# First norm of a two-layer backbone: scale products and sum of squares on TensorE, first pair's units by channel tile

## The diff under test

- The first norm's scale (8 tiles of w_mod) is no longer formed on VectorE. Its weights come untransposed as scale_in (8 loads of 512 KB), and TensorE multiplies them with the two conditioning columns, 8 fp32 matmuls of two columns a tile, into PSUM. Two of the 36 VectorE pieces are gone; the rest keep their places in the loops, numbered two lower.
- The conditioning vectors come as one 8 KB row; TensorE copies them to all partitions by four matmuls against a row of ones, and ScalarE applies SiLU from PSUM. Before, they came broadcast by a 1 MB DMA.
- The sum of squares: eight accumulating fp32 matmuls, no longer seven VectorE additions and one matmul.
- Coefficients are formed by pairs of tiles, and the first two weight units are taken channel tile by channel tile, both units together. VectorE forms the second piece of the shift between the tiles.
- The constants are loaded in two parts, and the masks come by way of the buffer of the third weight unit: its load waits until ScalarE has copied the masks, which it does after the eighth normed tile.

```diff
-        MOD_START = (0, 4)
-        MOD_PRE = {0: (4, 2), 1: (16, 2)}
-
-        STRETCH = {0: [(1, PAIRS - 1, 6)], 1: [(1, PAIRS - 1, 18)], 2: [(1, 9, 28), (9, PAIRS - 1, None)], 3: [(1, PAIRS - 1, None)]}
-        LAST_PIECE = {0: 15, 1: 27}
+        MOD_PRE = {0: (2, 2), 1: (14, 2)}
+
+        STRETCH = {0: [(1, PAIRS - 1, 4)], 1: [(1, PAIRS - 1, 16)], 2: [(1, 9, 26), (9, PAIRS - 1, None)], 3: [(1, PAIRS - 1, None)]}
+        LAST_PIECE = {0: 13, 1: 25}
...
+                    sp.dma_start(raw_of(2)[:, 0:N_MASKS], const_in[:, N_CONST:N_CONST + N_MASKS]).then_inc(masks_in_s, 16)
+                    sp.dma_start(const[:, N_FIRST:N_CONST], const_in[:, N_FIRST:N_CONST]).then_inc(const_rest, 16)
+                    sp.wait_ge(masks_done, 1)
...
-            sp.dma_start(cb[:, :, :], c_in.partition_broadcast(P)).then_inc(cb_in_s, 16)
-            sp.dma_start(x_res[:, :, :], x_in).then_inc(x_in_s, 16)
+            sp.dma_start(cb[0:1, :, :], c_in.unsqueeze(0)).then_inc(cb_in_s, 16)
             sp.dma_start(cols[:, :, :], cols_in).then_inc(cols_in_s, 16)
-            sp.dma_start(const[:, :], const_in[:, 0:N_CONST]).then_inc(const_in_s, 16)
-            sp.dma_start(sg[:, :, :].rearrange("p s t -> p (s t)")[:, 0:N_MASKS], const_in[:, N_CONST:N_CONST + N_MASKS]).then_inc(masks_in_s, 16)
-
-            sp.wait_ge(mod_step, 8)
+            sp.dma_start(const[:, 0:N_FIRST], const_in[:, 0:N_FIRST]).then_inc(const_in_s, 16)
+            sp.dma_start(x_res[:, 0:4, :], x_in[:, 0:4, :]).then_inc(x_in_s, 16)
+            sp.dma_start(x_res[:, 4:8, :], x_in[:, 4:8, :]).then_inc(x_in_s2, 16)
...
+            def scale_of(j):
+                return scale_w[:, j % 4, :] if j % 4 < 2 else (sg, gu)[j % 2][:, :, :].rearrange("p s t -> p (s t)")
+
+            def load_scale(j):
+                if j >= 4:
+                    pool.wait_ge(scale_mm, j - 3)
+                pool.dma_start(scale_of(j), scale_in[j]).then_inc(scale_in_s[j % 4], 16)
+
+            def load_half(q, half):
+                if q:
+                    pool.wait_ge(mod_step, 8 * q + 4 * half - 4)
+                pool.dma_start(mod_raw[:, half], mod_in[2 * q + half]).then_inc(mod_in_s[half], 16)
...
-            for q in range(*MOD_START):
-                load_piece(q)
+            load_half(0, 0)
+            load_scale(0)
+            load_scale(1)
+            load_half(0, 1)
+            load_scale(2)
+            load_scale(3)
+            load_half(1, 0)
+            load_scale(4)
+            load_scale(5)
+            load_half(1, 1)
+            load_scale(6)
+            load_scale(7)
...
-                        act.wait_ge(acc_done, 7 * n + d - 2)
+                        act.wait_ge(acc_done, 7 * n + d - 2 if n else d - 1)
...
-                act.wait_ge(derive_s, DERIVED_AB[n])
                 for d in range(KT):
+                    act.wait_ge(derive_s, DERIVED_AB[n] if n else FIRST_AB[d])
                     act.wait_ge(t_done, 8 * n + d + 1)
                     for s in streams(nt):
                         seg = n_t[:, d % 2, s * LAT:(s + 1) * LAT]
@@ -541,6 +569,8 @@
                                        bias=abg[:, n, 1, s, d:d + 1]).then_inc(aff_done, 1)
                     act.wait_ge(aff_done, AFF_BASE[n] + len(streams(nt)) * (d + 1))
                     act.activation(h_hi[:, d, 0:nt], n_t[:, d % 2, 0:nt], ACT.Copy).then_inc(h_hi_s, 1)
+                    if d in after:
+                        after[d]()
...
-            act.wait_ge(cb_in_s, 16)
+            act.wait_ge(cols_in_s, 16)
+            act.activation(cond[:, :, :].rearrange("p k s -> p (k s)"), cols[:, 0, C_COND:C_COND + 2 * KT], ACT.Silu).then_inc(cond_cols, 1)
             for s in range(2):
-                act.activation(cb[:, s, :], cb[:, s, :], ACT.Silu).then_inc(cb_ready, 1)
+                for part in range(2):
+                    act.wait_ge(cond_rows, 2 * s + part + 1)
+                    act.activation(cb[:, s, 512 * part:512 * part + 512], ps[:, 4 + 2 * s + part, :], ACT.Silu).then_inc(cb_ready, 1)
             for d in range(KT):
-                norm_square(0, d, T, (x_in_s, 16))
+                norm_square(0, d, T, (x_in_s2 if d >= 4 else x_in_s, 16))
+            split(0, 0, 0)
+            act.wait_ge(const_in_s, 16)
+            norm_rest(0, T, {1: lambda: split(1, 0, 0)})
             act.wait_ge(masks_in_s, 16)
-            act.activation(const_r[:, :], sg[:, :, :].rearrange("p s t -> p (s t)")[:, 0:N_MASKS], ACT.Copy).then_inc(masks_done, 1)
-            for slot in range(3):
-                split(slot, 0, 0)
-            act.wait_ge(const_in_s, 16)
-            norm_rest(0, T)
+            act.activation(const_r[:, :], raw_of(2)[:, 0:N_MASKS], ACT.Copy).then_inc(masks_done, 1)
+            split(2, 0, 0)
+            act.wait_ge(const_rest, 16)
...
-            dve.wait_ge(cb_ready, 2)
-            mod_pieces(0, 1)
-            for d in range(1, KT):
-                add_square(0, d, T)
-            mod_pieces(1, MOD_START[1] - 1)
+            dve.memset(n_rstd[0:1, 0:P], 1.0).then_inc(one_s, 1)
+
+            def shift_half(g):
+                dve.wait_ge(mod_step, 4 * g + 4)
+                h = 2 * (g % 2)
+                b = cols[:, 0, C_BMOD + 2 * g:C_BMOD + 2 * g + 2].unsqueeze(1).to_broadcast([P, 2, 2])
+                chained(tt(abg[:, 0, 1, :, 2 * g:2 * g + 2], mod_acc[:, :, h:h + 2], b, ALU.add))
+
+            def scale_half(g):
+                dve.wait_ge(scale_mm, 2 * g + 2)
+                a = abg[:, 0, 0, :, 2 * g:2 * g + 2]
+                b = cols[:, 0, C_BMOD + KT + 2 * g:C_BMOD + KT + 2 * g + 2].unsqueeze(1).to_broadcast([P, 2, 2])
+                w = cols[:, 0, C_NORM + 2 * g:C_NORM + 2 * g + 2].unsqueeze(1).to_broadcast([P, 2, 2])
+                chained(tt(a, ps[:, 4 + g, 0:4].rearrange("p (k s) -> p s k", k=2), b, ALU.add))
+                chained(stt(out=a, in0=a, scalar=1.0, in1=w, op0=ALU.add, op1=ALU.mult))
+
+            def scaled(d):
+                dve.wait_ge(rstd_done, 2)
+                if d >= 2:
+                    dve.wait_ge(h_lo_s, d - 1)
+                tt(n_t[:, d % 2, :], x_res[:, d, :], n_rstd[:, :], ALU.mult).then_inc(t_done, 1)
+
+            def first_remainder(d):
+                dve.wait_ge(h_hi_s, d + 1)
+                tt(h_lo[:, d, :], n_t[:, d % 2, :], h_hi[:, d, :], ALU.subtract).then_inc(h_lo_s, 1)
+
+            dve.wait_ge(cb_ready, 4)
+            dve.wait_ge(cols_in_s, 16)
+            mod_tile(0, 0, first=True)
+            mod_tile(0, 1, first=True)
+            shift_half(0)
+            mod_tile(0, 2, first=True)
+            mod_tile(0, 3, first=True)
+            shift_half(1)
             split(0, 0, 0)
-            dve.wait_ge(cols_in_s, 16)
-            derive(0, "ab")
-            dve.wait_ge(const_in_s, 16)
+            scale_half(0)
+            scaled(0)
+            scaled(1)
+            scale_half(1)
+            first_remainder(0)
+            first_remainder(1)
+            split(1, 0, 0)
+            scaled(2)
+            scaled(3)
+            mod_tile(1, 0)
+            first_remainder(2)
+            mod_tile(1, 1)
+            first_remainder(3)
+            shift_half(2)
+            scale_half(2)
+            scaled(4)
+            scaled(5)
+            mod_tile(1, 2)
+            first_remainder(4)
+            mod_tile(1, 3)
+            first_remainder(5)
+            shift_half(3)
+            scale_half(3)
+            scaled(6)
+            scaled(7)
+            first_remainder(6)
+            first_remainder(7)
             for d in range(2):
                 tt(sel_r[:, :, 64 * d:64 * d + 64], c_(K_ID + 8 * d, 8).unsqueeze(2).to_broadcast([P, 8, 64]),
                    c_(K_ID + 32 + 8 * d, 8).unsqueeze(2).to_broadcast([P, 8, 64]), ALU.add).then_inc(sel_done, 1)
-            norm_rest(0, T, [lambda: split(1, 0, 0), lambda: split(2, 0, 0)])
+            split(2, 0, 0)
+            dve.wait_ge(const_rest, 16)
...
+                if f > 0:
+                    two_tiles(0, b3, 0, nt, n)
+                    two_tiles(1, b3, 2, nt)
...
-            mean(0, T)
+            def condition_rows():
+                pe.wait_ge(one_s, 1)
+                pe.wait_ge(cb_in_s, 16)
+                for s in range(2):
+                    for part in range(2):
+                        pe.matmul(ps[:, 4 + 2 * s + part, :], n_rstd[0:1, 0:P], cb[0:1, s, 512 * part:512 * part + 512],
+                                  start=True, stop=True).then_inc(cond_rows, 1)
+
+            def first_mean():
+                pe.wait_ge(const_in_s, 16)
+                for d in range(KT):
+                    pe.wait_ge(sq_done, d + 1)
+                    pe.matmul(ps[:, 0, :], c_(K_MEAN, P), n_t[:, d % 2, :] if d else n_acc[:, :], start=(d == 0),
+                              stop=(d == KT - 1)).then_inc(mean_done if d == KT - 1 else acc_done, 1)
+
+            def scale_tile(j):
+                pe.wait_ge(scale_in_s[j % 4], 16 * (j // 4) + 16)
```

(74 more changed lines are left out.)

## What the kernel has to compute

```python
def rms_norm(x, w):
    ...
    return (y * w.astype(jnp.float32)).astype(x.dtype)
def modulate(h, shift, scale):
    return h * (1 + scale) + shift
def swiglu(h, w13, w2):
    g, u = jnp.split(h @ w13, 2, axis=-1)
    return (jax.nn.silu(g) * u) @ w2
...
    sc_lat = jax.nn.silu(c)
    sc_ctx = jax.nn.silu(c_ctx)
    for l in range(DEPTH):
        ml = adaln_chunks(sc_lat @ w_mod[l] + b_mod[l])
        mc = adaln_chunks(sc_ctx @ w_mod[l] + b_mod[l])
        xl = xl + 0.5 * ml[2] * swiglu(modulate(rms_norm(xl, norm_ffn1[l]), ml[0], ml[1]), ffn1_w13[l], ffn1_w2[l])
        xc = xc + 0.5 * mc[2] * swiglu(modulate(rms_norm(xc, norm_ffn1[l]), mc[0], mc[1]), ffn1_w13[l], ffn1_w2[l])
        ...
```

## Baseline

| what | value |
| --- | --- |
| median of 3 runs | 1942.84 us (1942.45 to 1943.91) |
| profiled execution | 1941.56 us, span 1939.9 us |
| TensorE matmul (PE) busy | 1767.7 us, 91% of the span |
| VectorE (DVE) busy | 1433.5 us, 74% |
| ScalarE (ACT) busy | 733.4 us, 38% |
| mean granted TensorE clock | 0.967 |
| PE busy from 0 to 60 us | 2.08 us |
| PE busy from 60 to 70, 70 to 80 us | 4.92, 8.25 us |
| PE busy in 80 to 100, 100 to 110, 110 to 300 us | 20.00, 9.11, 190.00 us |
| DVE busy in 10 to 20, 20 to 60, 110 to 120 us | 6.83, 37.79, 10.00 us |
| DMA in 0 to 10, 10 to 20, 20 to 30 us | 338, 375, 347 GB/s |

### Profiler output for the unedited kernel

One profiled execution on the slowest core, in us unless ns is written; L12 is line 12 of the kernel. 1 busy time (PEld: TensorE's weight loads), 2 busy tenths in 40 slices (PEclk: granted clock), 3 DMA queues, 4 the chain that ended last, 5 costly groups with the idle time before them and its releaser, 6 DMA issues.

```text
span 1939.9 us, 25326 instructions
## 1 busy us (share of the span) xinstructions
PE 1767.7 (91%) x9004; PEld 1449.7 (75%) x9004; DVE 1433.5 (74%) x2341; ACT 733.4 (38%) x1072; POOL 49.5 (3%) x97
## 2 busy tenths in 40 slices
PE   0699999988898898999999979999999799879999
PEld 0488888875676466888888768888887578569999
DVE  6888787877778666877777766878765778756665
ACT  3422222226646556222222252222222764654342
POOL 0000000000000000000000000000000000000000
PEclk9999999998999798999999989999999899889999
DMA  8544444412312013544444413444420321124442
GB/s 318 195 174 173 151 168 157 159 59 109 98 44 109 1 69 138 208 149 172 153 163 161 174 66 130 167 157 165 159 109 23 119 93 68 75 109 174 173 178 104
DMA packets 36860, 260.45 MB, mean 134 GB/s; under 512 B 4288, under 2 KB 5632, under 8 KB 6080
## 3 DMA queue, kind: packets, MB, share of 16 engines
q1 hardware_dynamic: 25920, 183.34, 25.7%
q0 software_dynamic: 10880, 76.32, 10.7%
HBM read 253.62 MB, written 5.24 MB: 133 GB/s over the span
## 4 chain that ended last, share of the span: by engine, by line
PE 78%; DVE 9%; ACT 8%; issue 3%; DMA 1%; DVEq 0%; ACTq 0%; SPq 0%; POOLq 0%
PE ps L1291 23%; PE ps L1292 23%; PE ps L1293 23%; DVE mod_prod L849 3%; ACT n_t L540 2%; PE ps L1353 1%; ACT h_hi L543 1%; PE ps L1560 1%; DMA mod_raw<-mod_in 1%; DVE x_res L930 1%; PE ps L1525 1%; DVE w_lo L826 1%; DVE w_lo L831 1%; ACT w_hi L498 1%; DVE n_acc L894 1%
## 5 line engine op out<-in xcount | busy, mean ns | idle before, releaser
L1291 PE MATMUL ps<-h_hi,w_hi 128*128 128x512 f32 (+1 forms) x1872 | 692.3, 370 | 78.2 <-DVE h_lo L901 68.6
L1292 PE MATMUL ps<-h_lo,w_hi 128*128 128x512 f32 (+1 forms) x1872 | 687.1, 367 | 0.0
L1293 PE MATMUL ps<-h_hi,w_lo 128*128 128x512 f32 (+1 forms) x1872 | 686.7, 367 | 0.0
L1291 PEld LDWEIGHTS ps<-h_hi,w_hi 128*128 128x128 f32 x1872 | 358.5, 192 | 147.9 <-issue 72.8
L930 DVE SCALAR_TENSOR_TENSOR x_res<-ps,abg,x_res 128x256 f32<-128x256 f32 x640 | 272.4, 477 | 178.8 <-PE ps L1293 178.1
L1293 PEld LDWEIGHTS ps<-h_hi,w_lo 128*128 128x128 f32 x1872 | 357.9, 191 | 58.4
L1292 PEld LDWEIGHTS ps<-h_lo,w_hi 128*128 128x128 f32 x1872 | 358.2, 191 | 56.8 <-issue 0.2
L826 DVE TENSOR_TENSOR w_lo<-raw,w_hi 128x2048 fp32r<-128x2048 f32 x132 | 301.9, 2287 | 75.3 <-ACT w_hi L498 75.3
L498 ACT ACTIVATE w_hi<-raw 128x2048 fp32r<-128x2048 f32 x132 | 252.3, 1911 | 272.3 <-PE ps L1293 250.4
L849 DVE CUSTOM_DVE_ANT_0 mod_prod<-mod_raw,cb 128x1024 f32<-128x1024 f32 x288 | 338.3, 1218 | 15.0 <-DMA mod_raw<-mod_in 13.6
L1291 PE MATMUL ps<-a_hi,w_hi 128*128 128x512 f32 (+1 forms) x704 | 257.8, 366 | 15.6 <-DVE a_lo L924 13.4
(11 more groups left out here) (181 smaller groups left out, 1209.9 us busy)
## 6 DMA issues: line engine op xcount, KB each, us to landing
raw<-ffn_in SPq DMA_DIRECT2D x132, 1024.0 KB, 4.8
mod_raw<-mod_in POOLq DMA_DIRECT2D x72, 1024.0 KB, 5.0
raw<-proj_in SPq DMA_DIRECT2D x20, 1024.0 KB, 5.0
raw<-out_w_in SPq DMA_DIRECT2D x8, 1024.0 KB, 6.0
x_spill<-x_res SPq DMA_DIRECT2D x2, 2048.0 KB, 7.2
x_res<-x_spill SPq DMA_DIRECT2D x2, 2048.0 KB, 7.7
cb<-c_in SPq DMA_DIRECT2D x2, 1024.0 KB, 4.5
x_res<-x_in SPq DMA_DIRECT2D x1, 2048.0 KB, 11.3
```

The lines of the kernel that those rows point to most:

```text
L1291: pe.matmul(dst, w_hi[:, slot, wsl], hi, start=first, stop=False)
L1292: pe.matmul(dst, w_hi[:, slot, wsl], lo, start=False, stop=False)
L1293: return pe.matmul(dst, w_lo[:, slot, wsl], hi, start=False, stop=last)
```

## Timing with the edit

Run time stayed within half a per cent, down by 0.37%.

The changed kernel took 1933.1 us (median of 9 runs, 1932.84 to 1941.27), the kernel before 1942.46 us (median of 9, 1941.92 to 1943.91). The ratio is 0.9963, with a 95% interval of 0.9952 to 0.9975: faster by 9.4 us by the medians, and by 7.2 us (4.9 to 9.3) by the ratio, as the changed kernel's executions spread more: five of the nine lie between 1932.8 and 1933.1 us, four between 1937.7 and 1941.3.

A forecast was written before the change was run, and what follows sets the result against it. VectorE was taken to bound the kernel until the first update of x_res; about 24 us off and 14 us of waits added gave 10 us, an update near 99 us, and a forecast of 1933 us, range 1924 to 1941.

The forecast's parts named there:

- The sum, 24 us off and 14 us added: VectorE up to the first x_res update: pieces 18.2 and additions 5.5 us removed, waits and small operations 14 us added; 10 us gained.
- The wait for scale tiles: VectorE's first coefficients follow TensorE's scale tiles 0 to 3, whose data shares the DMA with x and weights: 6 us.
- The late third weight unit: Loaded after the mask copy, behind the last normed tile; VectorE meets its remainder early and idles about 6 us after the norm.
- What the start saves stays saved: From 110 us to the end TensorE is busy without a gap, so the gain at the start should remain.
- One path up to the first update: Until the first update of x_res, at 108.7 us, VectorE bounds the kernel and holds TensorE back.
- The way to the other side: Scale tiles of 4 us at TensorE's slow clock delay last coefficients to 72, first update to 113: 1947 us; slower, chance 0.08.

## Review

### Why the prediction was right, and where its steps missed

**The main cause.** The kernel became faster, by 9.4 us by the medians, because VectorE had 22.7 us less to do before the first update of x_res, and lost 14.9 us of that to new waits. From VectorE's first reduction to that update its busy time fell from 87.4 to 64.7 us, and its idle time grew from 7.7 to 22.6 us. It also began 2.5 us earlier, at 10.7 instead of 13.2 us: its first weights landed at 7.5 us instead of 13.0, and the conditioning rows, now one 8 KB row and four small matmuls, were ready at 10.7. 2.5 + 22.7 - 14.9 = 10.3 us, the distance between the two first updates (108.25 and 98.0 us). That less work on VectorE is enough to make such a gain was shown by the kernel before with its two scale pieces cut to 64 of 1,024 columns (loads and reductions): 1928.5 us against 1942.0, 13.5 us, more than the whole change. The smaller loads are not what gained there, for VectorE's waits for loads grew by it, from 1.5 to 4.1 us. The share of the seven additions was not tested by itself.

**From the first update to the end.** Those times are of one execution of each kernel, and the changed kernel's took 1938.7 us, not 1933.1. Of its lead of 10.3 us, 2.4 were lost up to the first mixer and 4.5 in the second mixer's output, so that it reached the output only 3.1 us ahead. The loss in the output did not come again in a second profiled execution of the same kernel (286.7 us for that stretch, as in the kernel before, against 291.1). No execution near 1933 us was profiled. If such an execution, too, lost some 2.4 us up to the first mixer and nothing in the output, its first update came about 12 us early, an estimate from 9.4 + 2.4. So how the 9.4 us of the medians are made up in full is open.

**The sum, 24 us off and 14 us added: right in size, to the tenth by luck.** The forecast had the first update 10 us earlier; measured were 10.3. The forecast time was 1933 us and the median 1933.1, while the nine executions lie between 1932.8 and 1941.3 us and the ratio gives 7.2 us of gain, so the agreement to 0.1 us is luck. The 24 us (two pieces, seven additions) measured 22.7 net of the small coefficient operations, which the forecast had among the added 14. The waits added were more than forecast, 14.9 us against 12, and in the sum the earlier begin of 2.5 us, which the forecast did not have, stands against that.

**The wait for scale tiles: right in sum, wrong in place.** It was put at 6 us, all at the first coefficients, behind tiles 0 to 3. Measured were 2.05 us there and 4.58 us at tiles 6 and 7, which TensorE reaches only behind the first pair's matmuls of four channel tiles. With all eight tiles ahead of the pair the second wait was gone, the first update came at 93.4 us and the kernel took 1928.9 us, 4.2 us less by the medians.

**The late third weight unit: right.** Its load waits until the masks are copied. Forecast 6 us idle, measured 5.98. With the masks in a buffer of their own it was 0.84 us, and the kernel took 1929.2 us.

**A wait that the forecast did not have.** VectorE stood 4.66 us for the second half of the first modulation piece, which lay behind two scale loads in GpSimd's queue. It was not taken away by itself, so its price in time is open. The chain of waits does not pass through it: from 12.3 to 31.1 us it runs through the squares and the first four scale tiles on TensorE, behind the load of x, and VectorE then still waited 2.05 us for those tiles. So by this trace the wait should have cost little by itself, and the earlier begin of VectorE gained little; neither was tested. The 14.9 and the 2.5 us account for VectorE's time, and are not each the price of a cause.

**"What the start saves stays saved": missed by 2.4 us.** The lead was 10.3 us at the first update and 7.8 us at the first mixer. TensorE had stood 7.8 us before the first update, since VectorE was on the pieces of the gate; its granted clock was 0.50 from 98 to 104 us, and the first twelve matmuls were 0.43 us apart instead of 0.23: twelve times 0.2 us is the 2.4 us. The kernel before had 0.9 us of idle time there and stayed at clock 1.00. So did the kernel before with its two scale pieces cut short, and its lead was 13.1 us at both points. The Trainium skill, "TensorE: Matmul & The Clock Gate", Part 1, says the array's clock is gated to half when TensorE has been idle and released when it has been busy; the trace agrees at this restart, with 0.43 us and then 0.23 us a matmul.

**One path up to the first update: there are two.** The forecast had VectorE bound the kernel up to there. The pair began at 32.4 us (36 forecast), and this early start is neither the gain nor worthless. Put off to 46.9 us, with the scale tiles first, it cost nothing that shows. Put off to 55.9 us, with nothing else changed between the two kernels, it cost 10.5 us (1939.4 against 1928.9). TensorE's pair, the table load, SiLU and the rounding on ScalarE end in the same VectorE instruction as VectorE's own queue, and with the pair begun at 46.9 us both arrive within 2 us of each other (rounding done at 73.5 us, VectorE there at 75.0). With the masks apart and the scale tiles first in one kernel the second path was the longer one: 1934.7 us, which can't be told from the change itself, as the scale tiles waited for loads, the pair began at 52.4 us, and VectorE stood 8.48 us behind it.

**The way to the other side.** The forecast gave a small chance to scale tiles of 4 us each at the slow clock, which would hold up the last coefficients to 72 us and make the kernel slower. The price of a tile was nearly right: 3.55 us at half clock, and 1.84 us at full clock. The delay did not follow from it. The last coefficients came at 55.5 us, and with all eight tiles ahead of the pair and the last five at about 3.5 us each, they came at 50.9. In a second execution of the unedited change VectorE waited 2.9 us longer for tiles 2 and 3, and the first update was at 100.5 us.

### What to carry to other kernels

Count the leading engine's busy time up to the first point behind which everything is busy, then list the waits that the new order puts into the same queue: here 22.7 us off and 14.9 us back. Moving work from the busiest engine to an idle one pays by what it takes off the queue; an earlier start of the other engine pays only until its path and the queue arrive together. What two edits gain alone need not add up: scale tiles first gave 4.2 us and masks apart 3.9 us, and both together nothing that can be told, as the scale loads came later and the pair's path became the longer one.

### What the runs showed of the hardware

- TensorE's granted clock fell while its records showed it busy. From 21.3 to 31.1 us it ran fp32 matmuls of two columns with a weight load for each, busy 9.78 of 9.80 us (matmuls) and 9.65 us (weight loads), at a mean granted clock of 0.72; 16 such records, one scale tile, took 1.84 us at full clock and 3.55 us at half. With all eight tiles in a row ahead of the first pair the clock was 0.50 from 30 to 50 us, and the pair's first matmuls were 0.43 us apart.
- The granted clock has to be read beside the pace of the matmuls. In the kernel before it is given as 1.00 from 60 to 70 us, yet the first twelve matmuls of the pair, after 35 us of idle time, were 0.43 us apart, and the next ones 0.23.
- Loads on one queue came later when another queue had more to move. With the masks apart and the scale tiles first, the DMA moved 420 GB/s from 30 to 40 us instead of 308, with weight loads let go early, and the scale weights arrived later (TensorE waited 4.94, 0.20 and 2.69 us for them, against 2.57 us in all). The Trainium skill, "DMA: Bandwidth & Descriptors", section "Queues, rings and completion order", says that a DMA engine goes round robin between the queues that have work for it; the later arrival agrees with that, though no run here shows the order of single packets.
